# Where the moving operands of four SwiGLUs lie in SBUF, counted modulo 512 bytes

## What was changed

The tiles `xf`, `e` and `g` get some room (48, 64 and 32 elements of 4 bytes), and each SwiGLU lays its view of them at a skip of its own. The pads are changed so that these tiles begin at -64 (448 of 512). The weights do not move against the 512-byte grid; the small pad behind `ones` is now given back with the first stage. By the sizes, `raw_late`, `xT` and `rsq` go from 0 to +64, `sums` to +128, and `uu`, `snap`, `vv`, `ft` and `sq` to +192. No operation, size, loop or wait is changed.

| start in bytes of 512, from the weights | before, all | SwiGLU 0 | 1 | 2 | 3 | mixing |
|---|---|---|---|---|---|---|
| `xf_hi`, `xf_lo` | +64 | -32 | +32 | +96 | +128 | not used |
| `e_hi`, `e_lo` | +64 | -64 | -64 | +128 | +192 | not used |
| `g_hi`, `g_lo` | +64 | -64 | -32 | +32 | 0 | +64 |
| `xg_hi`, `xg_lo` | 0 | not used | not used | not used | not used | 0 |

```diff
+ROOM_X, ROOM_E, ROOM_G = 48, 64, 32
+SKIP_X, SKIP_E, SKIP_G = (8, 24, 40, 48), (0, 0, 48, 64), (0, 8, 24, 16, 32)
...
-        sb("pad_ones", [P, 104])
         with ExitStack() as first:
+            sb("pad_ones", [P, 104], into=first)
...
-        sb("pad_g", [P, 16])
-        g_hi = sb("g_hi", [P, 8, T], F32R)
-        g_lo = sb("g_lo", [P, 8, T], F32R)
-        sb("pad_late", [P, 112])
+        sb("pad_g", [P, 88])
+        g_high = sb("g_hi", [P, 8 * T + ROOM_G], F32R)
+        sb("pad_g_lo", [P, 96])
+        g_low = sb("g_lo", [P, 8 * T + ROOM_G], F32R)
...
-            sb("pad_xf", [P, 16], into=ffn)
-            xf_hi = sb("xf_hi", [P, KH, 7 * HALF], F32R, ffn)
-            xf_lo = sb("xf_lo", [P, KH, 7 * HALF], F32R, ffn)
-            sb("pad_sums", [P, 112], into=ffn)
+            sb("pad_xf", [P, 96], into=ffn)
+            xf_high = sb("xf_hi", [P, KH * 7 * HALF + ROOM_X], F32R, ffn)
+            sb("pad_xf_lo", [P, 80], into=ffn)
+            xf_low = sb("xf_lo", [P, KH * 7 * HALF + ROOM_X], F32R, ffn)
             sums = sb("sums", [P, 2, W], into=ffn)
-            sb("pad_e", [P, 16], into=ffn)
-            e_hi = sb("e_hi", [P, 2, T], F32R, ffn)
-            e_lo = sb("e_lo", [P, 2, T], F32R, ffn)
+            sb("pad_e", [P, 80], into=ffn)
+            e_high = sb("e_hi", [P, 2 * T + ROOM_E], F32R, ffn)
+            sb("pad_e_lo", [P, 64], into=ffn)
+            e_low = sb("e_lo", [P, 2 * T + ROOM_E], F32R, ffn)
...
         with ExitStack() as mix:
+            sb("pad_xg", [P, 112], into=mix)
...
+        def laid(buffer, rows, skip):
+            n = buffer.shape[1] // rows // HALF * HALF
+            return buffer[:, skip:skip + rows * n].rearrange("p (a n) -> p a n", a=rows)
+
+        xf_hi, xf_lo = ([laid(b, KH, n) for n in SKIP_X] for b in (xf_high, xf_low))
+        e_hi, e_lo = ([laid(b, 2, n) for n in SKIP_E] for b in (e_high, e_low))
+        g_hi, g_lo = ([laid(b, 8, n) for n in SKIP_G] for b in (g_high, g_low))
...
-            def terms(b, hi, lo, form, ks, start, stop):
+            def terms(i, b, hi, lo, form, ks, start, stop):
...
-                            xf_hi[:, k, x], xf_lo[:, k, x], start and k == ks[0], stop and k == ks[-1], True)
+                            xf_hi[i][:, k, x], xf_lo[i][:, k, x], start and k == ks[0], stop and k == ks[-1], True)
...
-                    f = mm3(b[:, :], hi[:, a], lo[:, a], g_hi[:, g, :], g_lo[:, g, :],
+                    f = mm3(b[:, :], hi[:, a], lo[:, a], g_hi[i][:, g, :], g_lo[i][:, g, :],
```

More of the change, by code:

```diff
@@ L472, in pair_of @@
             if n < PAIR_C:
-                return g_hi[:, n - PAIR_A, :], g_lo[:, n - PAIR_A, :]
+                return g_hi[-1][:, n - PAIR_A, :], g_lo[-1][:, n - PAIR_A, :]
             if n < PAIR_C + 6:
@@ L596, in ff_pass, with ff_of @@
             return 3 * (i // 2) + 2 * (i % 2)
+        def ff_of(p):
+            return 2 * (p // 3) + p % 3 // 2
         def down_done(i, n):
@@ L974, in product @@
                             hi, lo = (a[:, form * T:] for a in w[m])
-                            f = terms(bs[m], hi, lo, form, [k], k == 0, k == KH - 1)
+                            f = terms(i, bs[m], hi, lo, form, [k], k == 0, k == KH - 1)
                             if k == KH - 1:
@@ L1001, in up_pair @@
                             e.wait_ge(s["xgl"], ready + 4 * k + 1)
-                            f = terms(xs[m], hi, lo, 0, [k], k == 0, k == KH - 1)
+                            f = terms(i, xs[m], hi, lo, 0, [k], k == 0, k == KH - 1)
                     else:
-                        f = terms(xs[m], hi, lo, 0, ks, True, True)
+                        f = terms(i, xs[m], hi, lo, 0, ks, True, True)
                     f.then_inc(s["pr"], 1)
@@ L1012, in up_pair @@
                         e.wait_ge(s["xgl"], ready + 4 * (KH - 1) - 2)
-                        terms(ys[m], hi[:, T:W], lo[:, T:W], 1, range(KH - 1), True, False)
+                        terms(i, ys[m], hi[:, T:W], lo[:, T:W], 1, range(KH - 1), True, False)
                     for m in range(2):
@@ L1016, in up_pair @@
                         e.wait_ge(s["xgl"], ready + 4 * KH - 2)
-                        terms(ys[m], hi[:, T:W], lo[:, T:W], 1, [KH - 1], False, True).then_inc(s["pr"], 1)
+                        terms(i, ys[m], hi[:, T:W], lo[:, T:W], 1, [KH - 1], False, True).then_inc(s["pr"], 1)
                     e.wait_ge(s["xgl"], ready + 4 * KH - 1)
@@ L1022, in up_pair @@
                         b = free_bank(("Y", n, m))
-                        terms(b, hi[:, T:W], lo[:, T:W], 1, ks, True, True).then_inc(s["pr"], 1)
+                        terms(i, b, hi[:, T:W], lo[:, T:W], 1, ks, True, True).then_inc(s["pr"], 1)
                 for m in range(2):
@@ L1026, in up_pair @@
                     e.wait_ge(s["snap"], 6 * n + 1 + m)
-                    terms(xs[m], hi[:, T:W], lo[:, T:W], 4, ks, False, True).then_inc(s["pr"], 1)
+                    terms(i, xs[m], hi[:, T:W], lo[:, T:W], 4, ks, False, True).then_inc(s["pr"], 1)
                 if j == 0:
@@ L1033, in up_pair @@
                     b = free_bank(("Z", n, m))
-                    terms(b, hi, lo, 3, ks, True, True).then_inc(s["pr"], 1)
+                    terms(i, b, hi, lo, 3, ks, True, True).then_inc(s["pr"], 1)
                 for m in range(2):
@@ L1037, in up_pair @@
                     e.wait_ge(s["snap"], 6 * n + 3 + m)
-                    terms(xs[m], hi, lo, 5, ks, False, True).then_inc(s["pr"], 1)
+                    terms(i, xs[m], hi, lo, 5, ks, False, True).then_inc(s["pr"], 1)
                 for m in range(2):
@@ L1041, in up_pair @@
                     e.wait_ge(s["snap"], 6 * n + 5 + m)
-                    terms(bank_of(("Z", n, m)), e_hi[:, m, :], e_lo[:, m, :], 2, ks, False, True).then_inc(s["pr"], 1)
+                    terms(i, bank_of(("Z", n, m)), e_hi[i][:, m, :], e_lo[i][:, m, :], 2, ks, False, True).then_inc(s["pr"], 1)
                 for m in range(2):
@@ L1045, in up_pair, with down_terms @@
                     e.wait_ge(s["c22"], 2 * n + 1 + m)
-                    terms(xs[m], hi[:, T:W], lo[:, T:W], 6, ks, False, True).then_inc(s["pr"], 1)
-            def down_terms(b, hi, lo, col, first, count, start, stop):
+                    terms(i, xs[m], hi[:, T:W], lo[:, T:W], 6, ks, False, True).then_inc(s["pr"], 1)
+            def down_terms(i, b, hi, lo, col, first, count, start, stop):
                 for k in range(count):
@@ L1063, in down_part @@
                     b = free_bank(("dn2", i, c, 2 * q + h))
-                    down_terms(b, hi, lo, h * T, 4 * (c % 2), 4, True, True).then_inc(s["used"] if h else s["wt"], 1)
+                    down_terms(i, b, hi, lo, h * T, 4 * (c % 2), 4, True, True).then_inc(s["used"] if h else s["wt"], 1)
             def down_last(i, qs):
@@ L1074, in down_last @@
                     banks[q] = free_bank(("dn2", i, c, 2 * q)), free_bank(("dn2", i, c, 2 * q + 1))
-                    down_terms(banks[q][0], hi, lo, 0, 4 * (c % 2), 4, True, False)
-                    down_terms(banks[q][1], hi, lo, T, 4 * (c % 2), 4, True, False).then_inc(s["used"], 1)
+                    down_terms(i, banks[q][0], hi, lo, 0, 4 * (c % 2), 4, True, False)
+                    down_terms(i, banks[q][1], hi, lo, T, 4 * (c % 2), 4, True, False).then_inc(s["used"], 1)
                 for q in qs:
@@ L1081, in down_last @@
                     o = (q % 2) * T
-                    down_terms(banks[q][0], hi, lo, o, 4 * (CHUNKS % 2), 2, False, True).then_inc(s["wt"], 1)
-                    down_terms(banks[q][1], hi, lo, o + HALF, 4 * (CHUNKS % 2), 2, False, True) \
+                    down_terms(i, banks[q][0], hi, lo, o, 4 * (CHUNKS % 2), 2, False, True).then_inc(s["wt"], 1)
+                    down_terms(i, banks[q][1], hi, lo, o + HALF, 4 * (CHUNKS % 2), 2, False, True) \
                         .then_inc(s["used"] if q % 2 else s["wt"], 1)
@@ L1504, in finish @@
                 k, f = n // 2, XGF0[p] + 6 * (n // 2)
-                t = ft[:, k % 2, :, :]
+                t, to = ft[:, k % 2, :, :], xf_hi[ff_of(p)]
                 if n % 2 == 0:
                     e.wait_ge(s["xgf"], f + 1)
-                    e.activation(xf_hi[:, k, 0:HALF], t[:, 0, 0:HALF], ACT.Copy, scale=-1.0).then_inc(s["xgh"], 1)
+                    e.activation(to[:, k, 0:HALF], t[:, 0, 0:HALF], ACT.Copy, scale=-1.0).then_inc(s["xgh"], 1)
                     square(p, n)
@@ L1511, in finish @@
                 e.wait_ge(s["xgf"], f + 3)
-                e.activation(xf_hi[:, k, HALF:3 * HALF], t[:, 1, :], ACT.Copy).then_inc(s["xgh"], 1)
+                e.activation(to[:, k, HALF:3 * HALF], t[:, 1, :], ACT.Copy).then_inc(s["xgh"], 1)
                 e.wait_ge(s["xgf"], f + 5)
-                e.activation(xf_hi[:, k, 3 * HALF:5 * HALF], t[:, 2, :], ACT.Copy).then_inc(s["xgh"], 1)
+                e.activation(to[:, k, 3 * HALF:5 * HALF], t[:, 2, :], ACT.Copy).then_inc(s["xgh"], 1)
                 e.wait_ge(s["xgf"], f + 6)
```

(21 more changed lines are left out.)

## The program it belongs to

```python
def swiglu(h, w1, w3, w2):
    return (jax.nn.silu(h @ w1) * (h @ w3)) @ w2      # D_FF = 2816

def second_block(x, g_ffn1, w1_a, w3_a, w2_a, g_mix, w_in, ...):
    for l in range(2):
        h = rmsnorm(x, g_ffn1[l])
        x = x + 0.5 * swiglu(h, w1_a[l], w3_a[l], w2_a[l])
        h = rmsnorm(x, g_mix[l])
        ...
        x = x + merged @ w_o[l]
        h = rmsnorm(x, g_ffn2[l])
        x = x + 0.5 * swiglu(h, w1_b[l], w3_b[l], w2_b[l])
    return rmsnorm(x, g_final)
```

## Baseline

| of the profiled execution | value |
|---|---|
| its own time, by the span | 2790.7 us (timed runs: 2796.38 and 2796.81 us) |
| PE (TensorE matmul) busy | 2717.1 us, 97% |
| PEld (TensorE weight load) busy | 2179.0 us, 78% |
| DVE (VectorE) busy | 1768.2 us, 63% |
| ACT (ScalarE) busy | 1097.0 us, 39% |
| chain that ended last | PE 81%, DMA 10%, issue 3%, DVE 3% |
| of that chain, lines 657, 658, 659 | 24% each |

### Its profile

The page is one execution under the profiler, slowest core; times in us unless marked ns, Lnnn a source line. Parts: engine busy times, 40 slices in busy tenths (PEclk is TensorE's granted clock), DMA queues, the critical chain, the costliest instruction groups (busy, mean ns, idle before and its releaser), DMA issues.

```text
span 2790.7 us, 40252 instructions
## 1 busy us (share of the span) xinstructions
PE 2717.1 (97%) x15816; PEld 2179.0 (78%) x15816; DVE 1768.2 (63%) x2635; ACT 1097.0 (39%) x1594; POOL 425.3 (15%) x470
## 2 busy tenths in 40 slices
PE   9998999999799999999999999999999999999998
PEld 6576333333499998888889999999998888899997
DVE  6635222223697776665598777886777654787775
ACT  6832110010454444332354444554444332354443
POOL 3211000000221111101131110311101111221111
PEclk9999999999899999999999999999999999999999
DMA  5146999999466543332355654456542223365651
GB/s 215 46 176 247 421 420 420 420 420 421 168 183 175 164 136 101 108 100 91 101 130 167 173 164 136 122 162 177 153 136 90 95 92 108 99 174 143 175 159 61
DMA packets 138176, 505.65 MB, mean 181 GB/s; under 512 B 17025, under 2 KB 17537, under 8 KB 113153
## 3 DMA queue, kind: packets, MB, share of 16 engines
q1 hardware_dynamic: 101952, 422.36, 40.4%
q0 software_dynamic: 34688, 73.42, 12.8%
q10 hardware_dynamic: 1344, 7.23, 0.6%
HBM read 502.95 MB, written 4.19 MB: 182 GB/s over the span
## 4 chain that ended last, share of the span: by engine, by line
PE 81%; DMA 10%; issue 3%; DVE 3%; POOL 1%; ACT 1%; SPq 0%; DVEq 0%; ACTq 0%; POOLq 0%
PE bank L659 24%; PE bank L658 24%; PE bank L657 24%; PE bank L805 4%; DMA raw_more<-in_moe 3%; PE bank L840 2%; DMA raw<-in_moe 2%; DMA raw_over<-in_moe 2%; DMA raw_top<-in_moe 1%; PE bank L663 1%; PE bank L822 0%; DMA sums<-in_w_b 0%; DMA x_rows<-x_tok 0%; SPq L628 0%; DMA raw<-in_rec_in 0%
## 5 line engine op out<-in xcount | busy, mean ns | idle before, releaser
L657 PE MATMUL bank<-xf_hi,w_lo 128*128 128x256 f32 x2112 | 588.6, 279 | 11.3 <-DVE w_lo L1925 6.0
L1925 DVE TENSOR_TENSOR w_lo<-raw,w_hi 128x1024 fp32r<-128x1024 f32 (+1 forms) x344 | 430.5, 1265 | 266.0 <-ACT w_hi L1273 261.7
L659 PE MATMUL bank<-xf_hi,w_hi 128*128 128x256 f32 x2112 | 585.0, 277 | 0.0
L658 PE MATMUL bank<-xf_lo,w_hi 128*128 128x256 f32 x2112 | 585.0, 277 | 0.0
L1273 ACT ACTIVATE w_hi<-raw 128x1024 fp32r<-128x1024 f32 (+1 forms) x356 | 366.1, 1040 | 265.3 <-PE bank L659 250.1
L657 PEld LDWEIGHTS bank<-xf_hi,w_lo 128*128 128x128 f32 x2112 | 397.6, 188 | 18.3 <-issue 10.7
L658 PEld LDWEIGHTS bank<-xf_lo,w_hi 128*128 128x128 f32 x2112 | 397.6, 188 | 2.7 <-issue 1.2
L659 PEld LDWEIGHTS bank<-xf_hi,w_hi 128*128 128x128 f32 x2112 | 397.5, 188 | 0.0
L659 PE MATMUL bank<-g_hi,w_hi 128*128 128x512 f32 x832 | 327.5, 394 | 0.0
L658 PE MATMUL bank<-g_lo,w_hi 128*128 128x512 f32 x832 | 326.2, 392 | 0.0
L657 PE MATMUL bank<-g_hi,w_lo 128*128 128x512 f32 x832 | 323.4, 389 | 0.3 <-DVE g_lo L2381 0.3
(11 more groups left out here) (370 smaller groups left out, 4554.4 us busy)
## 6 DMA issues: line engine op xcount, KB each, us to landing
raw_more<-in_moe SPq DMA_DIRECT2D x96, 1024.0 KB, 26.7
raw_over<-in_moe SPq DMA_DIRECT2D x48, 1024.0 KB, 27.5
raw<-in_w_a SPq DMA_DIRECT2D x77, 512.0 KB, 6.3
raw<-in_w_b SPq DMA_DIRECT2D x76, 512.0 KB, 6.2
raw<-in_w_in SPq DMA_DIRECT2D x73, 512.0 KB, 3.5
raw_top<-in_moe SPq DMA_DIRECT2D x24, 1024.0 KB, 27.8
raw<-in_moe SPq DMA_DIRECT2D x24, 1024.0 KB, 28.3
sums<-in_w_a POOLq DMA_DIRECT2D x88, 256.0 KB, 4.7
```

The lines of the kernel that those rows point to most:

```text
L657: e.matmul(out, a_lo, b_hi, start=start, stop=False, skip_group_check=partial)
L658: e.matmul(out, a_hi, b_lo, start=False, stop=False, skip_group_check=partial)
L659: return e.matmul(out, a_hi, b_hi, start=False, stop=stop, skip_group_check=partial)
L1925: e.tensor_tensor(lo, source_of(k), hi.bitcast(F32), ALU.subtract).then_inc(s["lo"], 1)
```

## On the chip

Change in run time: +1.1%.

| | before | after |
|---|---|---|
| timed runs, us | 2796.38, 2796.81 | 2826.73, 2825.09 |
| median, us | 2796.6 | 2825.91 |
| ratio, 95% interval | | 1.011 [1.0085, 1.0134] |
| profiled execution, span | 2790.7 us | 2824.9 us |

A forecast was written before the change was run, and what follows sets the result against it. The prediction took TensorE's matmuls to bound the SwiGLUs. Of 6 us with `g` plus 6 us against `e`, a third was taken as won and no up loss: about -4 us, so 2792 us, range 2776 to 2809 us.

The forecast's parts named there:

- TensorE sets the time: In the SwiGLUs, matmuls follow each other without idle time ahead of the high-high ones; only their column rate can change.
- The up matmuls show no surplus and can only lose: The 3 x 2112 other up matmuls could lose 7 us, at 1% of 113 ns; nothing was taken as lost.
- the strongest case against it: In the SwiGLUs, some new offsets slow up and down products by 1.1%: 15 us, giving 2812 us; no chance of its own.
- odd multiples of 32 bytes: Among the new tile offsets, these above all might slow both products by 1.1%, within the 15 us case.
- 12 us are there to be won: 6 us from 2496 matmuls with `g`, 6 us from 3 x 352 against `e`; a third taken, about -4 us.

## Afterwards

### Why the prediction was wrong

The forecast was 2792 us with a range from 2776 to 2809 us; the kernel took 2825.91 us against 2796.6 us, 1.011 times as long. The main cause is that the change moved the x forms (`xf`, the moving operand of the up product) from +64 bytes of the weights, counted modulo 512 from the start of the weight tile, where an up matmul of 256 columns starts every 113.9 ns on average, to -32, +32, +96 and +128 bytes, where one starts every 118.3, 116.8, 119.9 and 119.6 ns. Over 4 x 1584 matmuls that is +30 us. With all three tiles put back to +64 and every other shift of the change kept, the kernel took 2797.54 us (1.0006 times before); with the x forms alone moved it took 2821.85 us (1.0084 times).

- **TensorE sets the time, and the change can act only through how fast a matmul gets its columns.** Right. TensorE was 97% busy before and after, VectorE's and ScalarE's busy times kept to within 4 us, and the steps of the matmuls add up to +33.2 us of the +34.2 us between the spans.
- **The up matmuls show no surplus and can only lose; nothing is taken as lost.** The first half was right, the second is the step that failed. The forecast named a possible loss of 1%, 7 us, and then set the term to 0 without a reason, although it carried 6336 of the matmuls on the path; it measured +30 us. Its price could be bounded from the profile of before: the same x forms, unmoved, stepped 120.0 ns against the sums of weights, at distance 0, and 113.9 ns against the weights, at distance +64. That pair is one product at two distances, 6 ns apart, and 6 ns by 6336 is 38 us. The prediction read it as a surplus of the `e` matmuls to be won, and not as what leaving +64 could cost.
- **In the strongest case against it, both products slow by 1.1%, which is 15 us.** The mechanism was right and its size was not, and the 2812 us of this case stood above the upper end of the stated range. The up product lost 18.91 / 4 = 4.7 ns, 4.1%, where 1.1% was taken; the down product 11.75 / 4 = 2.9 ns, 1.3%, on the 2112 matmuls that moved. The prediction took 2.5 ns on 2496, which is the same 6 us: it had counted in 384 matmuls of the mixing stage, whose `g` stays at +64. The 1.1% came from two widths at one distance, +64 (228.9 ns against twice 113.2), so it priced no move at all; that it fitted the down product is luck, and the up product had its own scale.
- **The slow places are those at odd multiples of 32 bytes above all.** Wrong. At +128 the up product stepped 119.6 ns and at +32 only 116.8. With TensorE alone, the narrow product steps 119.9 ns at 0, 96 and 256 bytes and 117.3 at 160. The wide one is fast at 0 and 64 only (227.0 and 229.0 ns); at 128 and 192 it steps 233.4 ns, as at 32.
- **12 us are there to be won in the products with `e` and `g`, and a third of it comes.** The change gave `e` 3.0 us and cost `g` 6.2 us, since three of its four new places (-64, -32, +32) step 233.3 to 233.8 ns and only the fourth, 0, steps 226.9. With `e` and `g` put where their steps are short, they did give 6.7 + 3.7 = 10.4 us, close to the 12; but the untouched x forms then lost 17.2 us, and the kernel took 2806.79 us, 1.0031 times before. The 12 us were not free: at +64 an up matmul steps 113.3 ns or 117.8 ns, and with `g` at distance 0 the stretches behind a down product all took the slow value.

That it is the distance and not an address was shown by moving the weights by 64 bytes, with `xf`, `g` and `xg` in place: the up product went from 113.9 to 120.0 ns, the mixing product from 226.9 to 233.3, and the down product, now at distance 0, fell from 228.9 to 227.1; the kernel took 2841.68 us in one run, beside 2794.72. That it needs no other engine was shown with TensorE alone at work: 512 columns stepped 227.0 ns at distance 0, 229.0 at 64 and 233.4 at 32.

The Trainium skill's page "TensorE: Matmul & The Clock Gate", section "Step-by-step: what each phase is for", says that the weight load and the moving operand have read ports of their own, so that loading the next weights takes no SBUF read bandwidth from the running matmul. The runs here show that the two are not independent in time: with TensorE alone at work, the byte distance between the two operands moved the step by up to 3% for 512 columns (227.0 to 234.2 ns) and by 2% for 256 (117.3 to 119.9 ns), and the measurement decides. Whether read bandwidth is what is short, no run shows. The Trainium skill's page "SBUF — State Buffer", section "SBUF: two separate sides", says that TensorE's accesses do not wait on other engines. The runs fit that: at the distances which the kernel uses, 512 columns stepped within 0.5 ns of the kernel's steps when all other engines were idle.

What stays open is how the two reads meet inside, and what TensorE carries over from one product to the next. The places of `e` and `g` shift an up product at +64 between its two values: with `g` at 0 and `e` at -64 it stepped 117.8 ns behind the one and 113.3 ns behind the other, over and over. But they do not fix it alone: with all three tiles at +64, two stretches of the same SwiGLU behind the same products stepped 117.8 and then 113.3 ns. What switches TensorE from one to the other is not shown; no run changed the order of the products alone, and a pause ahead of the up product was not tried.

### What to carry to other kernels

Where fp32r matmuls run back to back with a fresh weight load for each (no other type was run here), treat the distance between the stationary and the moving tile, modulo 256 bytes, as a tuning size: read the start-to-start step, not the mean of one, and compare it between products of the same width. Before tiles are moved, look for two products of the same moving operand against different stationary tiles; their difference times the count of matmuls is an estimate of what a move can cost. And tune the tiles together, because the places of the other products' tiles can change the step of one that stays: with each tile where its own step is shortest the kernel was 0.3% slower than with all of them at +64.

### What the runs showed of the hardware that was not expected

- The step of fp32r matmuls with 128 stationary columns depends on the distance between the operands with a period of 256 bytes: 512 columns take 226.9 to 234.2 ns, 256 columns 113.3 to 120.0 ns.
- The best place depends on the width. Distance 0 is the fastest for 512 columns (226.9 ns) and, with 96 bytes, the slowest for 256 columns (120.0 ns).
- For 256 columns at +64 there are two steps, 113.3 and 117.8 ns, and TensorE keeps one of them over many products: with only the x forms put back, nearly all 1584 up matmuls of the first SwiGLU stepped 117.8 ns. In the parts that repeat, the slow one was seen behind a product against `e` at distance +128 and behind a down product at 0, the fast one behind `e` at -64 and behind a down product at -32 or +32. With `e` at 0 and the down product at +64 both were seen, the slow one early in a SwiGLU and then the fast one to its end.
